# Prompt attention in a layer of a decoder step: both value products of a unit between the next unit's turnings, a third buffer for turned tiles, compressed values padded with zeros

### Which function is being tuned?

```python
# the prompt's part of nsa_attend: T = 512 tokens, 2 key/value groups, 4 heads in each, head size 64
s_c = einsum('bgrqd,bgcd->bgrqc', qh, kc) * scale + tab[:, :, rel_bucket(d_c)]
p_c = masked_softmax(s_c, d_c >= 0)
o_c = einsum('bgrqc,bgcd->bgrqd', p_c, vc)          # compressed keys and values (31 blocks)
...
s_s = einsum('bgrqd,bgqkd->bgrqk', qh, ks) * scale + bias_s
p_s = masked_softmax(s_s, (d_s >= 0)[:, :, None])
o_s = einsum('bgrqk,bgqkd->bgrqd', p_s, vs)         # selected blocks
...
s_w = einsum('bgrqd,bkgd->bgrqk', qh, kw) * scale + tab[:, :, rel_bucket(d_w)]
p_w = masked_softmax(s_w, mask_w)
o_w = einsum('bgrqk,bkgd->bgrqd', p_w, vw)          # window of 512
...
o = g[0] * o_c + g[1] * o_s + g[2] * o_w            # gates
```

### What was edited?

- `values(u, 0)`, which stood between the second turning of unit u and the scores of unit u + 2, moves behind the first turning of unit u + 1, right ahead of `values(u, 1)`. The last unit's two products follow its second turning.
- The turned tiles of branch 0 go into two buffers in turn (the new one lies in FX, over memory that has other uses at other times); their copy now waits for the values of the unit before the last instead of the last. Branch 1 keeps its one buffer.
- The compressed values stand in four blocks of 128 rows, one for each t, zero outside the 32 rows of that t, so that their product contracts over all 128 rows of PTC, with no row offset.

```diff
--- before.py
+++ after.py
@@ -155,6 +155,9 @@
         RCN = sb("RCN", [P, PST])
         MU = sb("MU", [P, T])
         STT = sb("STT", [TT, 9 * NT])
+        over_x = ExitStack()
+        FX = sb("FX", [P, HK * HT], F32, over_x)
+        over_x.close()
         FACX = sb("FACX", [P, HK * HT], F32R)
         ADS = RS[:, 0:2 * ACOL]
 
@@ -1793,7 +1796,7 @@
 
 
 
-        S1 = [("QT", 15 * T), ("NAT", 5 * 768), ("VCN", NB * P), ("KCS", 512), ("KCP", 64), ("VCP", P),
+        S1 = [("QT", 15 * T), ("NAT", 5 * 768), ("VCN", NB * P), ("KCS", 512), ("KCP", 64), ("gap0", P),
               ("QB", 512), ("WPL", 512), ("PX", 1584), ("gap", 16),
               ("K1", 4096), ("PTC", 1024), ("PCX", 1024), ("X2", 2048), ("GR", 16), ("GN", 96), ("POSN", P)]
         v1 = carve(AR1, AR1N, S1)
@@ -1968,7 +1971,7 @@
                                QT[NH * c:NH * c + NH, MG, TP:T].rearrange("h (b i) -> h b i", b=NB)).then_inc(gd_out, 16)
             pool.wait_ge(conv_done, 1)
             nc.gpsimd.memset(KCP[:, :], 0.0)
-            nc.gpsimd.memset(VCP[:, :], 0.0).then_inc(pool_prep, 1)
+            nc.gpsimd.memset(VCP[:, :, :], 0.0).then_inc(pool_prep, 1)
             nc.gpsimd.memset(v1["QB"][:, :], 0.0)
             pool.drain()
             for g in range(2):
@@ -2174,13 +2177,12 @@
                     if u % 4 == 0 and r >= 1:
                         pe.wait_ge(o_a, r)
                     for g in range(NG):
-                        nc.tensor.matmul(out[64 * g:64 * g + 64], VCP[32 * t:32 * t + 32, g * DH:(g + 1) * DH],
-                                         PTC[32 * t:32 * t + 32, REP * g + r, :], start=True, stop=False,
-                                         tile_position=(32 * t, 64 * g))
+                        nc.tensor.matmul(out[64 * g:64 * g + 64], VCP[:, t, g * DH:(g + 1) * DH], PTC[:, REP * g + r, :],
+                                         start=True, stop=False)
                 for k in range(t + 1):
                     for g in range(NG):
                         mm = nc.tensor.matmul(out[64 * g:64 * g + 64], NAT[:, k, c * P + g * DH:c * P + (g + 1) * DH],
-                                              PT[br][:, g, k * P:(k + 1) * P], start=False, stop=(br == 1 and k == t))
+                                              PT[pt_slot(u, br)][:, g, k * P:(k + 1) * P], start=False, stop=(br == 1 and k == t))
                 mm.then_inc(av_done, 1)
 
             scores(0, 0)
@@ -2199,15 +2201,15 @@
                 if u:
                     turn(u - 1, 0)
                 if u > 1:
+                    values(u - 2, 0)
                     values(u - 2, 1)
                 if u:
                     turn(u - 1, 1)
-                if u:
-                    values(u - 1, 0)
                 if u + 1 < NU:
                     scores(u + 1, 0)
                     scores(u + 1, 1)
                 sample_cmp_pe(pe, u - 1)
+            values(NU - 1, 0)
             values(NU - 1, 1)
 
             def turn_keys(p):
@@ -2381,7 +2383,7 @@
             act.wait_ge(cmp2, 2)
             act.wait_ge(pool_prep, KCP_ZERO)
             for t in range(4):
-                nc.scalar.activation(VCP[32 * t:32 * t + CP, :], ps[0:CP, 6, 0:P], ACT.Copy)
+                nc.scalar.activation(VCP[32 * t:32 * t + CP, t, :], ps[0:CP, 6, 0:P], ACT.Copy)
             for b in range(2):
                 vc = nc.scalar.activation(VCN[0:CS, 4 * b:4 * b + 4, :], ps[0:CS, 4 + b, :].rearrange("p (b n) -> p b n", b=4), ACT.Copy)
             vc.then_inc(vc_ready, 1)
@@ -2671,7 +2673,8 @@
         v4 = carve(AR2[:, base4:AR2N], AR2N - base4, [("X", 4 * 512), ("PT", 2 * 512)])
 
         VCN = v1["VCN"].rearrange("p (b n) -> p b n", b=NB)
-        KCS, KCP, VCP = v1["KCS"], v1["KCP"], v1["VCP"]
+        KCS, KCP = v1["KCS"], v1["KCP"]
+        VCP = v1["K1"][:, 2 * PAST + 2 * WIN:2 * PAST + 2 * WIN + 512].rearrange("p (t n) -> p t n", t=4)
         GN = v1["GN"].rearrange("p (c h t) -> p c h t", c=3, h=NH)
         GR = v1["GR"][:, 0:12].rearrange("p (a c) -> p a c", a=4)
         QB = v1["QB"].rearrange("p (b n) -> p b n", b=NB)
@@ -2682,7 +2685,7 @@
         PTC = v1["PTC"].rearrange("p (h n) -> p h n", h=NH)
         PCX = v1["PCX"].rearrange("p (h t c) -> p h t c", h=NH, t=4)
         X = [v[:, q * 512:(q + 1) * 512] for v in (v4["X"], v1["X2"]) for q in range(4)]
-        PT = [v.rearrange("p (g n) -> p g n", g=NG) for v in (v4["PT"], v1["PCX"])]
+        PT = [v.rearrange("p (g n) -> p g n", g=NG) for v in (v4["PT"], v1["PCX"], FX[:, 0:2 * 512])]
         NU, TOP = 4 * REP, 3.0e38
         SPN = RAW[:, 1, 0:512]
         EXS = T2[:, 0, 0:480].rearrange("p (g b t) -> p g b t", g=4, b=NB)
@@ -2922,6 +2925,9 @@
         def xslot(u, i):
             return 4 * (u % 2) + i
 
+        def pt_slot(u, br):
+            return 1 if br else 2 * (u % 2)
+
         def pt_on_act(u, br):
             return br == 0 or step(u)[1] == 3
 
@@ -2937,12 +2943,14 @@
                 return
             n = (step(u)[1] + 1) * P
             eng.wait_ge(t_done, 2 * u + br + 1)
-            if u:
-                eng.wait_ge(av_done, 2 * (u - 1) + br + 1)
+            if br and u:
+                eng.wait_ge(av_done, 2 * (u - 1) + 2)
+            elif not br and u > 1:
+                eng.wait_ge(av_done, 2 * (u - 2) + 1)
             if eng is nc.scalar:
-                nc.scalar.activation(PT[br][:, :, 0:n], ps[:, 4:6, 0:n], ACT.Copy).then_inc(pt_a, 1)
+                nc.scalar.activation(PT[pt_slot(u, br)][:, :, 0:n], ps[:, 4:6, 0:n], ACT.Copy).then_inc(pt_a, 1)
             else:
-                nc.vector.tensor_copy(PT[br][:, :, 0:n], ps[:, 4:6, 0:n]).then_inc(pt_d, 1)
+                nc.vector.tensor_copy(PT[pt_slot(u, br)][:, :, 0:n], ps[:, 4:6, 0:n]).then_inc(pt_d, 1)
 
         def o_evac(act, r):
             act.wait_ge(av_done, 8 * (r + 1))
```

### Where does the old version spend its time?

One profiled execution on the slowest core, in us unless ns is written; L12 is line 12 of the kernel. 1 busy time (PEld: TensorE's weight loads), 2 busy tenths in 40 slices (PEclk: granted clock), 3 DMA queues, 4 the chain that ended last, 5 costly groups with the idle time before them and its releaser, 6 DMA issues.

```text
span 1260.1 us, 25031 instructions
## 1 busy us (share of the span) xinstructions
PE 1220.3 (97%) x9304; PEld 1090.7 (87%) x9304; DVE 800.9 (64%) x1460; ACT 572.1 (45%) x1015; POOL 192.7 (15%) x379
## 2 busy tenths in 40 slices
PE   5999999999999999999999998999999999999997
PEld 3899999999999998998556667999999999978775
DVE  2787778742323366242578866588988888733466
ACT  3365555532211135252466655146555666523443
POOL 3000000000000036642292061031000000041000
PEclk9999999999999999999989999989999999999999
DMA  9835555556332235768352064623333323394564
GB/s 295 278 105 183 163 176 170 172 174 207 127 119 77 85 100 123 168 167 250 85 126 60 2 202 119 214 93 98 101 101 92 97 87 92 108 290 128 160 188 127
DMA packets 222195, 179.88 MB, mean 143 GB/s; under 512 B 48136, under 2 KB 199480, under 8 KB 222025
## 3 DMA queue, kind: packets, MB, share of 16 engines
q1 hardware_dynamic: 215201, 160.28, 43.5%
q0 software_dynamic: 6896, 18.35, 4.9%
HBM read 169.47 MB, written 13.35 MB: 145 GB/s over the span
## 4 chain that ended last, share of the span: by engine, by line
PE 88%; DVE 5%; ACT 3%; DMA 2%; issue 1%; DVEq 1%; SPq 0%; POOL 0%; ACTq 0%; POOLq 0%
PE ps L1500 30%; PE ps L367 26%; PE ps L1101 9%; PE ps L326 3%; PE ps L2990 2%; PE ps L2165 2%; PE ps L1656 2%; PE ps L2182 1%; PE ps L2978 1%; DMA RAW<-in_w_ffn_out_dram 1%; PE ps L309 1%; PE ps L2155 1%; PE ps L2274 1%; PE ps L1708 1%; PE ps L447 1%
## 5 line engine op out<-in xcount | busy, mean ns | idle before, releaser
L1500 PE MATMUL ps<-UH,WH 128*128 128x288 f32 x512 | 152.2, 297 | 0.9 <-DVE RS L1588 0.9
L1500 PE MATMUL ps<-UH,WL 128*128 128x288 f32 x512 | 150.9, 295 | 0.0
L1500 PE MATMUL ps<-UL,WH 128*128 128x288 f32 x512 | 150.7, 294 | 0.0
L1500 PE MATMUL ps<-TB,WH 128*128 128x288 f32 x736 | 148.7, 294 | 0.0
L286 DVE TENSOR_TENSOR WL<-RAW,WH 128x1024 fp32r<-128x1024 f32 x61 | 75.7, 1243 | 113.5 <-ACT WH L282 111.4
L282 ACT ACTIVATE WH<-RAW 128x1024 fp32r<-128x1024 f32 x61 | 64.3, 1055 | 142.0 <-PE ps L367 128.7
L1500 PEld LDWEIGHTS ps<-TB,WH 128*128 128x128 f32 x736 | 118.1, 188 | 0.0
L1448 DVE TENSOR_TENSOR WL<-RAW,WH 128x512 fp32r<-128x512 f32 x144 | 98.9, 687 | 28.7 <-ACT WH L1443 28.7
L1500 PE MATMUL ps<-TB,WL 128*128 128x288 f32 x368 | 108.7, 295 | 0.0
L367 PE MATMUL ps<-UH,WH 128*128 128x288 f32 x480 | 103.7, 297 | 1.6 <-DVE WL L286 1.6
L1443 ACT ACTIVATE WH<-RAW 128x512 fp32r<-128x512 f32 x144 | 90.3, 627 | 28.7 <-PE ps L1500 23.5
(11 more groups left out here) (458 smaller groups left out, 2724.8 us busy)
## 6 DMA issues: line engine op xcount, KB each, us to landing
AW<-in_w_ada_dram SPq DMA_DIRECT2D x42, 512.0 KB, 4.5
RAW<-in_w_ffn_in_dram SPq DMA_DIRECT2D x72, 256.0 KB, 2.9
RAW<-in_w_ffn_out_dram SPq DMA_DIRECT2D x36, 512.0 KB, 3.9
RAW<-in_w_ffn_in_dram SPq DMA_DIRECT2D x34, 512.0 KB, 3.9
AR<-in_w_ffn_in_dram SPq DMA_DIRECT2D x18, 512.0 KB, 3.8
AR<-in_w_ada_dram SPq DMA_DIRECT2D x7, 1024.0 KB, 11.4
RAW<-in_w_ffn_out_dram SPq DMA_DIRECT2D x16, 448.0 KB, 3.7
AR<-in_w_ada_dram SPq DMA_DIRECT2D x14, 512.0 KB, 6.2
```

The costliest lines, as they stand in the source:

```text
L1500: mm = nc.tensor.matmul(acc(bank), W[g % 4][:, k * P:(k + 1) * P], R[:, k, :], start=(k == 0 and z == 0 and i in (0, 1, 3)), stop=(k == HK ...
```

### How long did it take before?

| what | us |
|---|---|
| device time, median of 3 | 1262.13 |
| profiled execution, span | 1260.1 |
| TensorE matmul busy (97% of the span) | 1220.3 |
| VectorE busy (64%) | 800.9 |
| ScalarE busy (45%) | 572.1 |
| GpSimd busy (15%) | 192.7 |
| the loop over 16 units, first turning to the first turning of sample keys | 645.24 to 724.86 |

### What did the forecast say?

TensorE's nearly unbroken stream was taken as the bound, ScalarE and VectorE nearly as full. Stalls of 8 us against 3 us work, 3 us values and 1.5 us sample matmuls, plus 0.5 us, gave +1 us: 1263.0 us, range 1259.5 to 1265.5.

### Did it help?

Change in run time: +0.42%.

The kernel after takes 1268.41 us (median of five runs, 1265.88 to 1268.94); the kernel before took 1261.96 us beside it. The ratio is 1.0042, with an interval of 1.0030 to 1.0053. Run once more, the same kernel took 1268.01 us against 1263.47 us, a ratio of 1.0035 (1.0022 to 1.0047). The change makes the kernel slower by about 0.4%, some 5 us: the two intervals stand for 3 to 7 us.

The account below looks back on a forecast made before the run.

Parts of the forecast that it names:

- new stalls: Between second and next first turnings, behind the 384- and 512-wide units: about 1 us each, 8 us over four rounds.
- 7 us set against them: Across the kernel: 3 us work saved, 3 us values filling waits, 1.5 us sample matmuls, less 0.5 us at the end.
- The change of TensorE's work: In the sixteen units: TensorE work taken away, 3 us saved in all.
- saved by the padding: Compressed product in each of 16 units: about 0.27 us instead of 0.37 us, 1.6 us saved.
- two blocks of values standing together: Value blocks now side by side in the units: perhaps 1.5 us more saved.
- sample matmuls: Sample matmuls on TensorE: 1.5 us of them hide in the new stalls.
- values that would fill old waits: Moved values, such as before the second turning of a wide unit: about 3 us now fill old waits.
- given up at the end of the loop: Last unit's values, now all behind its turnings: about 0.5 us more lost.
- Two readings that the forecast started from: In the loop: ScalarE and VectorE nearly as full as TensorE; widest unit's ScalarE copy starts 1.1 us after the turning.
- The forecast's strongest way to the other side: VectorE, fed scores over 1 us earlier, shrinks stalls to a third: 1258.5 us; chance 0.2 for faster by over 0.2%.

### Why was the prediction wrong?

The forecast was 1263.0 us, with 1259.5 to 1265.5 as its range: 1 us more than before, out of 8 us of new stalls and 7 us set against them. Measured were 1268.4 us, outside the range.

**The main cause.** Between the second turning of a unit and the first turning of the next, TensorE has to wait until another engine has copied the turned tile out of PSUM and the next tile is weighted. In the kernel before, `values(u, 0)` and the scores filled this place. The change leaves only the scores there and puts `values(u, 0)` between the two turnings of the next unit, where the second turning has to wait for it; only in the 512-wide unit was there an old wait, part of which it fills. The bare place now holds idle time: its length is set by the copy and the weighting on the other engines, and not by what TensorE has to do in it. In the third round (a round is the four units of 512, 384, 256 and 128 columns) some 4.2 us of values went away from between second turnings and next first turnings, and these stretches became only 1.4 us shorter, while the stretches between the two turnings of a unit became 2.8 us longer. Over rounds two to four, at the full granted clock, the idle time before the turnings rose from 3.6 to 9.5 us, and the rounds took 60.46 us instead of 56.24 us. Two experiments show it from both sides. With 1.5 us of extra scores per round in the bare places, the three rounds of the changed kernel stayed at 60.46 us, while those of the kernel before grew by 4.55 us. With `values(u, 0)` put back into the place, behind the scores, and the rest of the change left in, they took 55.66 us, and the kernel's time was that of before (ratio 0.9995, 0.9985 to 1.0004).

**The change of TensorE's work** was forecast as 1.6 us saved by the padding and 1.5 us by two blocks of values standing together, which is 2.3 us for three of the four rounds. The padding held: a product padded to 128 rows takes 0.27 us up to the next block instead of 0.37 us, and with the padding alone TensorE was busy 1.5 us less in three rounds, of which 0.8 us showed in their length and none in the run times (ratio 0.9992, 0.9983 to 1.0002). The whole change took 1.7 us of busy time out of these rounds, 52.6 to 50.9 us, so that little is left for the blocks standing together. The Trainium skill, in TensorEngine Tiling (Array Packing), section Key Properties, says that "Changing tiling mode (not just tile) drains the TensorE". The trace has a cost that would fit it, the 0.10 us by which the 32-row product was dearer than the full-height one; that a drain makes it is not shown by a run here.

**The new stalls** at the two bare places, behind the 512- and the 384-wide unit, were forecast at 1 us each per round, 8 us in all, of which 1.5 us would be filled by sample matmuls. In sum this held: in the four rounds the first turnings of the 384- and the 256-wide units waited 0, 1.45, 1.02, 1.02 and 0.46, 0.48, 0.69, 1.06 us, 6.2 us in all, where before they had not waited. The mechanism was the one named. Behind the 384-wide unit VectorE makes the copy and then the weighted tile, in that order, and began the copy only when the turning was done (0.96 us, from 698.76 us), so the turning that needs both came 1.7 us after the end of the last. The Trainium skill, TensorE: Matmul & The Clock Gate, section "Architectural detail: the array is 16× 32×32, not 1× 128×128", has VectorE and ScalarE as strict first-in first-out. The trace agrees in this round: the copy ran ahead of the weighted tile. Behind the 512-wide unit it was ScalarE's copy that ended the wait in rounds three and four, and in round two, at 1.45 us, VectorE's weighted tile.

**The step that failed is what was set against them**: 3 us of values that would fill old waits, with only 0.5 us given up at the end of the loop. By the forecast the idle time before the turnings should have grown by 4 us over the loop (8 less 1.5 less 3 plus 0.5); it grew by 6.9 us, from 6.5 to 13.4 us, and the new stalls are 6.2 us of this. So the other waits did not shrink by 2.5 us, but grew by 0.7 us; some 0.5 us of this lies in the first round, where the granted clocks of the two traces differ. Rounds two to four, at the full clock, show the rest. The wait in the middle of the 512-wide unit shrank from 0.74 to 0.31 us, three times, 1.3 us. The other old waits stayed (0.18 us ahead of the second turning of the 128-wide unit became 0.15 and 0.24 us) or grew (0.64 to 1.06 us ahead of round four). The wait behind the 256-wide unit of the last round, where no scores are left, grew from 0.42 to 1.37 us, twice the 0.5 us forecast. Added up: 5.7 us of new stalls, 0.8 us less of the old waits, 0.95 us more at the end, and 1.7 us less work make 4.2 us. The last round alone took 18.16 us instead of 15.85 us, because both kinds of loss meet in it: 2.1 us of the new stalls, with no sample matmul to fill the one behind the 384-wide unit, and the 0.95 us. The sum treated each stall as if it stood alone; but a unit whose second turning waits behind two blocks of values hands its delay on to the copy, the weighting and the next unit. Two readings that the forecast started from were off as well, and neither enters its sum by much: ScalarE and VectorE were called nearly as full as TensorE, but of the 79.6 us of the loop before TensorE was busy 74.0, VectorE 64.7 and ScalarE 51.3 us; and the ScalarE copy behind the 512-wide unit starts 1.0 us after the turning's end, not 1.1 us.

**The forecast's strongest way to the other side**, that VectorE would run ahead once it had its scores earlier and the stalls would shrink to a third, did not come. The scores did come earlier, but the second turning, from which VectorE must copy, came later: VectorE stood idle for 1.46 us until the second turning of the 384-wide unit was done, where it had been 0.58 us before.

**The size.** A loop 4.2 us longer in rounds two to four, and not longer in the first, fits the ratios of 1.0042 (1.0030 to 1.0053) and 1.0035 (1.0022 to 1.0047), which are 4 to 5 us of the 1262 us. The two profiled executions differ by 6.4 us. Of that, 1.3 us is the arrival of the input at the start (first turning at 12.62 us in the trace before and at 13.04 to 13.90 us in all the others, two of them with the old order), and 1.5 us a stretch with a granted clock of 0.71 in the sample stage. Such a stretch came in five of the eight traces, two of them of kernels in the old order, and failed to come in two of the new order. What places it is open. The trace of before had its own slow stretch in the first round, so that the loops as a whole differ by only 2.6 us.

### What carries over to other kernels?

When two engines take turns at one buffer, independent work that one of them does between handing it over and getting it back may cost nothing, and the same work elsewhere its full length. Before moving it, ask what the place will hold once it is gone, and what waits for the work in its new place. Sum the stalls over a whole round, and over the last round by itself, where the next unit's work is missing. To see whether a place has slack, double a harmless product in it: here 1.5 us of it a round cost 1.5 us in one order and nothing in the other.

### What did the runs show of the hardware?

A granted clock below full came for some microseconds at different places in different runs (means over the stretch): 0.66 over 10 us at the loop's start in the trace before, 0.83 there in that of after, and full clock there with the padding alone; and 0.71 over 5 us in the sample stage of after. The stretch in the sample stage came in five of eight traces, behind waits of TensorE of 0.47, 0.92 and 1.27 us, which were the same to 0.01 us in the traces without it. The 52 value products in it took 4.7 to 4.8 us in these five traces and 3.21 us in the other three. One such stretch costs about 1.5 us, a third of the effect looked for, so that two profiled executions alone would not have given its size.
